# Three of four column chunks of the memory's values multiplied between the units of the output projection

## The diff under test

Only the first of four column chunks of the values (8 units) is still multiplied inside the recurrence; the other 24 units stand alternately with the 24 late units of the output projection. Inside the recurrence the 40 units that are left are spread over the same ticks. The values' later chunks go to two other PSUM banks (`late_bank`) and other staging tiles. The reading back of keys and values starts after the last unit of the values instead of during the output projection, into other buffers; the places of the weight units are assigned anew: eight buffers at `OFF_X` (`by_mid`) serve until the `o` stage, where before eight at `OFF_Y` did from the end of the values on. The gate product of the group C tail moves to another bank, beside the mean's product.

```diff
+V_IN_WKV = 1
+VU = 2 * KT // XH
+FILL = [("k", n) for n in range(2 * KT)] + [("v", n) for n in range(V_IN_WKV * VU)] + [("out", n) for n in range(OUT_EARLY)]
+LATE_V = [("v", n) for n in range(V_IN_WKV * VU, 2 * KT)]
+LATE_OUT = [("out", n) for n in range(OUT_EARLY, 2 * KT)]
+TRUNK = [x for n, late in enumerate(LATE_OUT) for x in [late] + LATE_V[n:n + 1]] + LATE_V[len(LATE_OUT):]
+U_TRUNK = U_K + len(FILL)
+UNIT = {x: U_K + n for n, x in enumerate(FILL + TRUNK)}
+V_DONE = UNIT[LATE_V[-1]] + 1
...
+        by_mid = [(v, RING + n) for n, v in enumerate(slots(*(OFF_X + UK * P * n for n in range(8))))]
...
-        CYCLE = by_raw + by_end + by_more + by_chunk[2:]
+        MIX = by_raw + by_end + by_chunk[2:] + by_mid
+        LAST_MIX = U_O + 24
+        CYCLE = by_raw + by_end + by_chunk[2:] + by_more
+        START = by_raw + by_chunk + by_end + by_mid
...
-        F_UNITS = K_UNITS + V_UNITS
+        F_UNITS = len(IN_WKV)
...
+        late_bank = (gp[:, 0, 1, :], gp[:, 1, 0, :])
...
         def pe_values_of(pe, n):
 
-            c, kk = n // (V_UNITS // V_CHUNKS), n % (V_UNITS // V_CHUNKS)
+            c, kk = n // VU, n % VU
+            banks = m_bank if c < V_IN_WKV else late_bank
...
+                if c == V_IN_WKV:
+                    pe.wait_ge(S("wkv_updates1"), nth(BY_DVE, LAST, "S"))
+                if c:
                     for m in range(2):
                         pe.wait_ge(S(f"v_out{m}"), c)
...
+        KV_BACK = V_DONE - U_TRUNK + 2
...
-        k_all, v_all = wk(OFF_X, KT, NM), wk(OFF_X + 4096, 2, DM)
+        k_all, v_all = wk(OFF_Y, KT, NM), wk(OFF_Y + 4096, 2, DM)
...
+        for c in range(V_IN_WKV, V_CHUNKS):
+            task(UNIT["v", (c + 1) * VU - 1], "memory values", c)
...
         def pe_trunk(pe):
-            for i in range(OUT_EARLY, len(OUT_UNITS)):
-                pe_out(pe, i)
+            for i, (kind, n) in enumerate(TRUNK):
+                if kind == "out":
+                    pe_out(pe, n)
+                else:
+                    wait_lo(pe, U_TRUNK + i)
+                    pe_values_of(pe, n).then_inc(unit_done, 1)
                 pe_tail(pe, i)
...
-            if i == 4:
-                wait_lo(act, U_OUT + RAW_FROM - 1)
-                act.dma_start(k_all, O["mem_k"]).then_inc(S("kv_loaded"), 16)
             if i in (8, 16):
                 load_cache(act, (i - 8) // 8)
-            if i == 12:
-                act.dma_start(v_all, O["mem_v"]).then_inc(S("kv_loaded"), 16)
+            if i == KV_BACK - TRUNK_LOADS:
+                for n in range(2):
+                    act.wait_ge(S(f"kv_stored{n}"), 16 * (KT // 2 + V_CHUNKS))
+                act.wait_ge(unit_done, V_DONE)
+                act.dma_start(k_all, O["mem_k"]).then_inc(S("keys_loaded"), 16)
+            if i == KV_BACK - TRUNK_LOADS + 2:
+                act.dma_start(v_all, O["mem_v"]).then_inc(S("values_loaded"), 16)
...
-                if u == U_OUT + MORE_FROM:
-                    sp.wait_ge(unit_done, U_OUT)
-                if u == U_OUT + CHUNK_FROM:
+                if u == CHUNK_FROM:
                     sp.wait_ge(S("wkv_updates0"), nth(BY_DVE, LAST - 1, "S"))
-                if u == U_OUT + CYCLE_FROM + RING:
+                if u == END_FROM:
                     sp.wait_ge(S("wkv_updates1"), nth(BY_DVE, LAST, "S"))
+                if u == MID_FROM:
+                    wait_lo(sp, UNIT["out", AHEAD_OUT - 1])
+                if u == MORE_FROM:
+                    sp.wait_ge(S("a_out"), XH)
...
-            OUT_AT = (6, 8, 10, 33, 34, 35, 36, 48, 61, 62, 63)
-            for n in range(F_UNITS):
-                load(A["w_k"][n] if n < K_UNITS else A["w_v"][n - K_UNITS], U_K + n)
-                if n in OUT_AT:
-                    load_out(OUT_AT.index(n))
-            for n in range(RAW_FROM, len(OUT_UNITS)):
+            OUT_AT = (6, 8, 10, 25, 26, 27, 28, 33)
+            for i, (kind, n) in enumerate(IN_WKV):
+                load(A["w_" + kind][n], U_K + i)
+                if i in OUT_AT:
+                    load_out(OUT_AT.index(i))
+            for n in range(len(OUT_AT), AHEAD_OUT):
                 load_out(n)
+            for kind, n in TRUNK:
+                if kind == "v":
+                    load(A["w_v"][n], UNIT[kind, n])
+                elif n >= AHEAD_OUT:
+                    load_out(n)
```

More of the change, by code:

```diff
@@ L340, in program @@
         by_conv = [(v, DEEP + n) for n, v in enumerate(slots(*(W0 + 9184 + UK * P * n for n in range(3))))]
-        by_idle = [(v, DEEP + 12 + n) for n, v in enumerate(slots(in0 + 18 * T, in0 + 4 * T, OFF_MISC + T))]
+        MORE = 10
+        by_idle = [(v, DEEP + MORE + n) for n, v in enumerate(slots(in0 + 18 * T, in0 + 4 * T, OFF_MISC + T))]
         spent = wk(in0, 18, T)
@@ L345, in program @@
         by_once = [(v, DEEP + n) for n, v in enumerate(spent_views)]
+        by_mid = [(v, RING + n) for n, v in enumerate(slots(*(OFF_X + UK * P * n for n in range(8))))]
         by_more = [(v, RING + n) for n, v in enumerate(slots(*(OFF_Y + UK * P * n for n in range(8))))]
-        by_chunk = [(v, DEEP + 8 + n) for n, v in enumerate(slots(W0, W0 + UK * P, W0 + 2080, W0 + 2080 + UK * P))]
+        by_chunk = [(v, DEEP + 6 + n) for n, v in enumerate(slots(W0, W0 + UK * P, W0 + 2080, W0 + 2080 + UK * P))]
         by_end = [(v, DEEP + n) for n, v in enumerate(slots(W0 + 6176, W0 + 6176 + UK * P))]
         IDLE = len(by_idle)
-        RAW_FROM = IDLE + len(by_once)
-        MORE_FROM, CHUNK_FROM = RAW_FROM + RING, RAW_FROM + RING + 8
-        CYCLE_FROM = CHUNK_FROM + 4
-        CYCLE = by_raw + by_end + by_more + by_chunk[2:]
+        AHEAD_OUT = IDLE + len(by_once)
+        IN_WKV = [x for x in FILL if x[0] != "out"]
+        LOADS = [UNIT["out", n] for n in range(AHEAD_OUT, OUT_EARLY)]
+        LOADS += [u for u in range(U_TRUNK, U_END) if u >= U_Q or u not in [UNIT["out", n] for n in range(AHEAD_OUT)]]
+        MIX = by_raw + by_end + by_chunk[2:] + by_mid
+        LAST_MIX = U_O + 24
+        CYCLE = by_raw + by_end + by_chunk[2:] + by_more
+        START = by_raw + by_chunk + by_end + by_mid
+        CHUNK_FROM, END_FROM, MID_FROM = (LOADS[n] for n in (RING, RING + 4, RING + 6))
+        MORE_FROM = next(u for u in LOADS if u >= LAST_MIX)
         def place(u):
-            d = u - U_OUT
             if u < 2 * FIRST:
@@ L363, in place @@
                 return (by_conv + by_raw)[(u - FULL_END - RING) % (3 + RING)]
-            if d < 0:
+            if u < U_K + len(IN_WKV):
                 return by_raw[(u - U_K) % RING]
[L366 to L376, removed]
+            if u not in LOADS:
+                return (by_idle + by_once)[[UNIT["out", n] for n in range(AHEAD_OUT)].index(u)]
+            n = LOADS.index(u)
+            if n < len(START):
+                return START[n]
+            if u < LAST_MIX:
+                return MIX[(n - len(START)) % len(MIX)]
+            return CYCLE[(n - len(START)) % len(CYCLE)]
         PLACES = [place(u) for u in range(U_END)]
-        raw_sems = raw_landed + [S(f"raw_more_landed{n}") for n in range(12)] + [S(f"staged{n}") for n in range(3)]
+        raw_sems = raw_landed + [S(f"raw_more_landed{n}") for n in range(MORE)] + [S(f"staged{n}") for n in range(3)]
         STAGED = 32
@@ L1140, in program @@
         v_stage = tuple(wk(OFF_STG + 288 + CW * n, CW) for n in range(2))
+        v_stage_late = tuple(wk(OFF_OWN + 4 * KT * TO + 2048 + CW * n, CW) for n in range(2))
         c_g2 = wk(GT * TO + KT * TO, G)
@@ L1195, in program @@
         K_END = [F_TICK[2 * t + 1] for t in range(KT)]
-        V_END = [F_TICK[K_UNITS + (c + 1) * V_UNITS // V_CHUNKS - 1] for c in range(V_CHUNKS)]
+        V_END = [F_TICK[K_UNITS + (c + 1) * VU - 1] for c in range(V_IN_WKV)]
         m_bank = (mp[:, 3, :], gp[:, 1, 1, :])
+        late_bank = (gp[:, 0, 1, :], gp[:, 1, 0, :])
         m_row = own_sum[:, :, :].rearrange("p a t -> p (a t)")
@@ L1238, in pe_values_of @@
                     for x, y, a, b in ((mh, hi, k == 0, False), (ml, hi, False, False), (mh, lo, False, k == KT - 1)):
-                        last = nc.tensor.matmul(m_bank[m], x[:, k, rows], y[:, s, w], start=a, stop=b)
+                        last = nc.tensor.matmul(banks[m], x[:, k, rows], y[:, s, w], start=a, stop=b)
             return last
@@ L1250, in pe_mem, with act_values, act_values_store, dve_values @@
                 last.then_inc(unit_done, 1)
+        def act_values(act, c):
+            act.wait_ge(unit_done, UNIT["v", (c + 1) * VU - 1] + 1)
+            if c == 0:
+                act.wait_ge(S("kv_stored0"), 16 * KT // 2)
+                act.wait_ge(S("mem_scales"), 2)
+            else:
+                act.wait_ge(S("kv_stored0"), 16 * (KT // 2 + c))
+            stage, bank = (v_stage[0], m_bank[0]) if c < V_IN_WKV else (v_stage_late[0], late_bank[0])
+            nc.scalar.activation(stage, bank, ACT.Copy, scale=mem_rs[:, 0:1]).then_inc(S("v_out0"), 1)
+        def act_values_store(act, c):
+            for m in range(2):
```

(63 more changed lines are left out.)

42 lines of the change are left out of this document (22 added, 20 removed).

## The computation

```python
h = rmsnorm(x, g_mix);  P = h @ w_in            # four groups A, B, C, D of 512 channels
y_A = gated conv;  y_B = retention;  y_D = conv module
S = wkv7_scan(...)                              # C: 8 heads of 64, the recurrence over tokens
y_C = (layernorm(o_c) * g + b + bonus) * gate
x = x + concat[y_A, y_B, y_C, y_D] @ w_out      # "out"
mn = rmsnorm(mem, g_mem)                        # 256 memory tokens
mk = mn @ wk_x;  mv = mn @ wv_x                 # keys and values, both also outputs
q = rmsnorm(x, g_xa) @ wq_x                     # "q"
s = q mk^T * 512**-0.5;  o = softmax(s) mv      # 4 heads of 512
x = x + o @ wo_x                                # "o"
x = x + relu(rmsnorm(x, g_mlp) @ w_up)**2 @ w_down   # "up", "down"
y = rmsnorm(x, g_final)
```

## The kernel as it stood

| | |
|---|---|
| time, median of 2 runs | 1286.46 us (1279.49 to 1293.43) |
| the profiled execution's own time | 1276.89 us |
| its span, slowest core (6) | 1275.1 us; the other cores 1268.0 to 1275.0 us |
| TensorE (PE) busy | 1201.0 us, 94% |
| weight loads of TensorE (PEld) | 911.8 us, 72% |
| VectorE (DVE) busy | 869.1 us, 68% |
| ScalarE (ACT) busy | 626.5 us, 49% |
| DMA | 304.51 MB, mean 239 GB/s |
| granted TensorE clock, by core | 0.986 to 0.995 |

### Its profile

One profiled execution on the slowest core, in us unless ns is written; L12 is line 12 of the kernel. 1 busy time (PEld: TensorE's weight loads), 2 busy tenths in 40 slices (PEclk: granted clock), 3 DMA queues, 4 the chain that ended last, 5 costly groups with the idle time before them and its releaser, 6 DMA issues.

```text
span 1275.1 us, 23093 instructions; the slowest of 8 cores (1268.0 to 1275.1 us)
## 1 busy us (share of the span) xinstructions
PE 1201.0 (94%) x9365; PEld 911.8 (72%) x9365; DVE 869.1 (68%) x1458; ACT 626.5 (49%) x808; POOL 4.0 (0%) x10
## 2 busy tenths in 40 slices
PE   5898999999999999999999889998999999998997
PEld 5798999998979999988887545445555554554553
DVE  5695344434265666666666679778999988787886
ACT  4501112214252333333334567657888877666765
POOL 0000000000000000000000000000000000000000
PEclk9999999999999999999999999999999999999999
DMA  8836545435197953544455899999999999999996
GB/s 263 282 110 208 165 152 168 133 104 158 34 285 252 226 156 113 186 151 141 154 157 174 289 326 329 349 304 310 331 328 331 340 327 330 342 331 327 336 336 214
DMA packets 105949, 304.51 MB, mean 239 GB/s; under 512 B 13134, under 2 KB 35182, under 8 KB 105330
## 3 DMA queue, kind: packets, MB, share of 16 engines
q1 hardware_dynamic: 84176, 277.61, 67.1%
q10 hardware_dynamic: 21668, 25.43, 6.7%
HBM read 293.67 MB, written 9.33 MB: 238 GB/s over the span
## 4 chain that ended last, share of the span: by engine, by line
PE 58%; DMA 24%; DVE 12%; ACT 3%; issue 2%; SPq 1%; ACTq 0%; DVEq 0%
PE gp L1930 17%; PE gp L2258 11%; DMA work<-in_w_down 11%; DVE lo L411 6%; PE gp L2273 5%; PE mp L1239 4%; DMA raw<-in_w_in 4%; PE gp L1239 4%; PE gp L1222 3%; DMA raw<-in_w_down 3%; PE mp L1222 3%; DMA raw_first<-in_w_in 3%; ACT hi L2157 2%; PE mp L1408 2%; PE gp L1408 2%
## 5 line engine op out<-in xcount | busy, mean ns | idle before, releaser
L411 DVE TENSOR_TENSOR lo<-work,hi 128x1024 fp32r<-128x1024 f32 x267 | 322.5, 1222 | 61.0 <-ACT hi L2157 56.0
L2157 ACT ACTIVATE hi<-raw 128x1024 fp32r<-128x1024 f32 x183 | 193.3, 1058 | 331.1 <-DMA raw<-in_w_in 96.6
L2157 ACT ACTIVATE hi<-work 128x1024 fp32r<-128x1024 f32 x267 | 279.6, 1059 | 98.8 <-PE gp L1930 41.3
L1930 PE MATMUL gp<-hi,own_parts 128*65 128x512 f32 x832 | 263.9, 398 | 12.7 <-DVE lo L411 7.6
L411 DVE TENSOR_TENSOR lo<-raw,hi 128x1024 fp32r<-128x1024 f32 x183 | 221.9, 1219 | 49.9 <-ACT hi L2157 48.8
L2258 PE MATMUL gp<-x_parts,hi 128*128 128x260 f32 x1088 | 198.9, 284 | 3.8 <-DVE lo L411 3.8
L1930 PE MATMUL gp<-hi,hidden_parts 128*65 128x512 f32 x512 | 163.8, 401 | 13.6 <-DVE lo L411 13.3
L1930 PEld LDWEIGHTS gp<-hi,own_parts 128*65 128x65 f32 x832 | 108.5, 137 | 93.3 <-issue 13.9
L2258 PEld LDWEIGHTS gp<-x_parts,hi 128*128 128x128 f32 x1088 | 167.7, 188 | 6.7 <-issue 4.1
L1930 PE MATMUL gp<-lo,own_parts 128*65 128x512 f32 x416 | 164.3, 395 | 0.0
L2258 PE MATMUL gp<-x_parts,lo 128*128 128x260 f32 x544 | 153.7, 282 | 0.0
(11 more groups left out here) (375 smaller groups left out, 1592.4 us busy)
## 6 DMA issues: line engine op xcount, KB each, us to landing
work<-in_w_up SPq DMA_DIRECT2D x96, 512.0 KB, 13.1
work<-in_w_down SPq DMA_DIRECT2D x96, 512.0 KB, 19.0
raw<-in_w_in SPq DMA_DIRECT2D x79, 512.0 KB, 5.4
raw<-in_w_v SPq DMA_DIRECT2D x32, 512.0 KB, 3.7
raw<-in_w_up SPq DMA_DIRECT2D x32, 512.0 KB, 13.9
raw<-in_w_down SPq DMA_DIRECT2D x32, 512.0 KB, 19.0
raw<-in_w_k SPq DMA_DIRECT2D x29, 512.0 KB, 4.3
work<-in_w_out SPq DMA_DIRECT2D x24, 512.0 KB, 9.5
```

What stands on the lines that cost most here:

```text
L411: nc.vector.tensor_tensor(shaped(lo[:, u % RING, :], u), raw_slot(u), shaped(hi[:, u % RING, :], u).bitcast(F32), ALU.subtract).then_inc(l ...
L1930: last = nc.tensor.matmul(bank, x[:, k, :], y[:, s, w], start=a, stop=b)
L2157: nc.scalar.activation(shaped(hi[:, u % RING, :], u), raw_slot(u), ACT.Copy).then_inc(hi_ready, 1)
```

## A guess before measuring

TensorE was taken to bound the recurrence and loads everything behind it. Terms: -42 + 38 + 2 + 11 = +9 us, of which buffers may return about 4; forecast 1290 us, range 1262 to 1311 us.

## Timing with the edit

New time over old: 1.0078, so slower.

| | before | after |
|---|---|---|
| median | 1288.64 us (25 runs) | 1298.65 us (26 runs) |
| ratio | | 1.0078, 95% interval 1.0053 to 1.0103 |
| span of the profiled run, slowest core | 1275.1 us | 1298.6 us |
| spans of cores 0 to 5 in it | 1268.0 to 1275.0 us | 1280.5 to 1288.2 us |

What follows compares the result with a forecast made beforehand.

Steps and rivals of the forecast that it cites:

- The recurrence: 42 us forecast: Recurrence, bound by TensorE: each of 24 removed units gives back about 1.75 us, not 3, since it covers a wait.
- Loads, 38 us for 24 units: Behind the recurrence, bound by loads: 24 more units of 512 KB at 1.58 us each cost 38 us.
- the lost lead, 2 us: Recurrence's last steps: about nine units loaded ahead before, into buffers that now come free later; charged 2 us.
- The mixed stretch: 104 us forecast: Output projection with moved units: TensorE needs 24 x (6 + 12) matmuls x 0.24 = 104 us.
- 11 us of idle load engines: Mixed stretch: DMA could bring 65 units, 37 are left, 16 fit ahead, about 5 are caches; idle some 7 units.
- The lead in buffers should return 4 us: Attention stage behind the mixed stretch: units ahead in buffers smooth it and may return about 4 us.
- The way to the other side: Removed units return nearly 2.8 us, 67 in all, loads stay busy: -27, 1259 us; faster by over 2% had chance 0.12.

## Looking back

### Why the prediction held in its range, and which of its steps failed

The prediction was 1290 us, almost no change, with a range of 1262 to 1311 us; measured were 1298.65 us, a ratio of 1.0078. It said that work moves out of the recurrence, which TensorE bounds, and that what this gives back is paid again behind it, in loads. Work moved and was paid again, but the recurrence gave back more than was said, and the price behind it is TensorE's time in the mixed stretch (the units of the output projection and, after the change, the 24 units of the values among them), for which the sum had the wrong terms. That the forecast came within 9 us is in part luck: the recurrence gave back 18 us more than forecast (60 against 42), everything behind it cost 26 us more (73 against 38 + 2 + 11 - 4 = 47), and these two misses nearly cancel.

**Main cause.** Taking 24 units out of the recurrence gave back 60 us (294.6 to 234.4 us), and the same 24 units cost 75 us in the mixed stretch (45.6 to 120.5 us). TensorE needs its full 24 x 2.8 = 67 us for them there, since it had only 12 us of slack in that stretch before (45.6 us for 24 units of 1.4 us), and what it stands idle or works slowly did not shrink but grew to 20 us: on core 0 its waits rose from 7.6 to 9.6 us, and behind some of them it works at the lower clock. The `q` stage behind it gained 1.5 us. The sum, +13 us, is that of the profiled runs; timed were 10. That TensorE and no load sets the stretch was shown by giving the loads more room: with four more units loaded ahead the kernel was no faster (ratio to the kernel before 1.0111, interval 1.0065 to 1.0156, against 1.0078), and in both kernels none of TensorE's waits there was for a split. The loads are the next limit, close behind: with 44 us of TensorE's work on the moved units left out the time fell only 10 us, with half of those units' loads and splits left out 6 us, with both 24 us.

**The recurrence: 42 us forecast, 60 measured.** The step said that a tick (one step of the recurrence) without a unit lasts 2.0 to 2.4 us, read from the vector chain of one tick, so that a unit gives back 1.75 us. It gives 2.5. Two things were missed. The chain that was read is the long one; in a later pair of ticks one operation of 0.42 us stood between the products, the second chunk's products covered it, and the next tick's began after 1.21 us. And a unit's own split, 1.22 us, leaves VectorE with it: with the products thinned in place inside the recurrence but the splits kept, 56 us less of TensorE work shortened it by only 36 us, and VectorE was busy 81% there against 67%. That is an argument for the split as the cause; no run took the splits out alone.

**Loads, 38 us for 24 units, and the lost lead, 2 us.** The price per unit, 512 KB at 331 GB/s, stood: from the `o` stage on both kernels take the same 453 us. The Trainium skill, "DMA: Bandwidth & Descriptors", section "Specifications", gives about 358 GB/s as HBM's limit for one core; the 331 GB/s of this trace lie 8% below that. But these terms don't make the time of the mixed stretch, since it is the slower of two limits and not their sum. The lead (units landed and not yet used at the recurrence's end) was mis-sized too: 18 units before and 7 after, and 11 units are worth 11 x 1.58 = 17 us of loads (512 KB at 331 GB/s each), not 2. Counted by loads, those 17 us are most of what the forecast lacks behind the recurrence. But that count doesn't say what sets the time: with four of the 11 units given back, the load engines only stood idle longer (DMA share 0.86 instead of 0.91). In the kernel before, where the loads bind from the `q` stage on, holding back the last twelve loads by 20 us cost 14.6 us; in the kernel after the lead is refilled while TensorE works on the values (17 units ahead at the start of `q`), so there its loss costs nothing that these runs can show.

**The mixed stretch: 104 us forecast, 120.5 measured.** The prediction had this number, and used it only to find 11 us of idle load engines. Both come out: the DMA share of 0.91 leaves 11 us of 117.5 idle, and the matmuls take 24 x 4.2 = 101 us. But the stretch costs TensorE's time, and not the loads' with the idle added. Left out were waits: twice 2.4 us for the columns of the gate product, twice 1.8 us for the eviction of a chunk of the values, and matmuls at the lower clock behind some of them. With the steps of the norm tail (the gate product is one) three units apart instead of two, the gate's wait went, the stretch was 9.5 us shorter and the time 3.7 us. The change had set the gate product two units earlier, where the product that uses its columns before it was not yet read. The 9.5 us are read from the profiles; the 3.7 us are at the edge of the noise (1.0033 to 1.0065 against 1.0053 to 1.0103). No run left the gate product at its old place.

**The lead in buffers should return 4 us, and returned 1.5.** At the start of `q` 17 units lie ahead instead of 12, worth 8 us of loads. Against it, `q` now holds more of the reading back of keys and values (7.35 MB on the scalar engine's queue instead of 5.83, 4.6 us at 331 GB/s), and its DMA share is 0.95 instead of 1.00, about 3 us, as full buffers let no load start.

The way to the other side that was named (67 us back in the recurrence and a mixed stretch that keeps the loads busy) was near in its first half. It failed in the second: TensorE and not the loads bound the stretch.

### What to carry to other kernels

A stretch costs the larger of its limits, not a sum over them: reckon the time of the stretch by each engine with the moved work in it, and only then add the stretches up. Here TensorE's 120 us against 46 before, beside 60 us won elsewhere, were the whole result. What eases one limit of two that lie close returns little, 10 us of 44, and the units that lie ahead at each boundary show where the rest went; and what lies ahead in buffers matters only where the loads bind behind it: 11 units less cost 14.6 us in the kernel before, and 4 units more brought nothing in the kernel after.

### What the runs showed that I had not expected

Behind a stall of 2.4 us TensorE's matmuls of 512 columns started 0.43 us apart instead of 0.23 for some microseconds, at the 1.2 GHz level; four stalls of 1.8 to 2.4 us and the slow matmuls behind some of them made up most of 16 to 20 us in a stretch of 101 us of matmuls. With half of every second unit's load and split left out the waits were at most 0.9 and 1.4 us long, the granted clock was 1.00 instead of 0.97, and the stretch, with the same matmuls, took 11 us less. And two buffers that shared a landing counter with later places held the load queue for 23 us after they were free, which cost nothing as long as TensorE was the limit.
